# Two sparse mixers whose first four projection tiles are made from the unnormed residual, with the norm's factor multiplied onto their outputs

## What was changed

In both layers `modulated_norm` is replaced by a `LateFactor` whose scaled tiles are written over the free half of the residual (`h[:, :, 0:S]`), and whose small results use bank 4 instead of bank 1. The tiles a 0, a 1, g 0 and g 1 (m below N_LATE = 4) are projected from these scaled tiles. PE runs `late.sums` after tile 1 and `late.spread` after tile 2. ACT runs `late.scale` first (behind its wait for in_cleared), `late.root` after taking tile 1, `late.keep` after tile 2. DVE then multiplies the eight scaled tiles by the factor, giving u for the other tiles, for which PE waits ahead of tile 4; then it multiplies a and g by the factor. The g tiles are now only copied out; the sigmoid of both is one instruction on ACT after `take(4)`, and `convolve` waits for it.

```diff
-def sparse_mixer(K, R, layer, u, deps, k_ready, ahead):
+def sparse_mixer(K, R, layer, u, deps, late, ahead):
+    N_LATE = 4
...
             name, _ = tiles[m]
+            if m == N_LATE:
+                pe.wait_ge(sg["applied"].sem, at["applied"] + KT)
...
                     if m == 0:
-                        need(pe, k_ready(k))
+                        need(pe, late.gained(k))
                     K.arrived(pe, first[m] + k)
-                    mm = pe.matmul(K.bank(m % 2, S), K.block(first[m] + k), u[:, k, 0:S], start=(k == 0), stop=(k == KT - 1))
+                    mm = pe.matmul(K.bank(m % 2, S), K.block(first[m] + k), u[:, k, 0:S] if m >= N_LATE else late.out[:, k], start=(k == 0), stop=(k == KT - 1))
...
             project(m)
-            if m == 9:
+            if m == 1:
+                late.sums(pe)
+            elif m == 2:
+                late.spread(pe)
+            elif m == 9:
...
-            if name == "a":
-                ins = act.activation(ga[:, i, :], ps, ACT.Copy)
-            elif name == "g":
-                ins = act.activation(gs[:, i, :], ps, ACT.Sigmoid)
+            if name in ("a", "g"):
+                ins = act.activation((ga if name == "a" else gs)[:, i, :], ps, ACT.Copy)
...
+        late.scale(act)
         for m in range(len(tiles)):
             take(m)
-            if m == 12:
+            if m == 1:
+                late.root(act)
+            elif m == 2:
+                late.keep(act)
+            elif m == 4:
+                act.wait_ge(sg["applied"].sem, at["applied"] + KT + 1)
+                act.activation(gs, gs, ACT.Sigmoid).then_inc(sg["in_active"].sem, 1)
+            elif m == 12:
...
+        def scale():
+            need(dve, late.kept())
+            for k in range(KT):
+                dve.tensor_tensor(out=u[:, k, 0:S], in0=late.out[:, k], in1=late.factor, op=ALU.mult).then_inc(sg["applied"].sem, 1)
+            dve.wait_ge(sg["in_taken"].sem, at["in_taken"] + N_LATE)
+            for x in (ga, gs):
+                ins = dve.tensor_tensor(out=x, in0=x, in1=bc(late.factor, 1, 2), op=ALU.mult)
+            ins.then_inc(sg["applied"].sem, 1)
+
         def convolve():
-            dve.wait_ge(sg["in_taken"].sem, at["in_taken"] + 4)
+            dve.wait_ge(sg["in_active"].sem, at["in_active"] + 1)
...
         dve.wait_ge(sg["in_cleared"].sem, at["in_cleared"] + 1)
+        late.presum(dve)
+        late.invert(dve)
+        scale()
         convolve()
...
-            kr, _ = modulated_norm(K, h, S, S, plain("norm_mix_pre"), None, u2, [], tiles)
+            late = LateFactor(K, h, plain("norm_mix_pre"), h[:, :, 0:S], tiles, 4)
```

More of the change, by code:

```diff
@@ L1653, with __init__ @@
 class LateFactor:
-    def __init__(self, K, h, gain, out, src_ready):
-        self.K, self.h, self.gain, self.out, self.src_ready = K, h, gain, out, src_ready
+    def __init__(self, K, h, gain, out, src_ready, bank=1):
+        self.K, self.h, self.gain, self.out, self.src_ready, self.bank = K, h, gain, out, src_ready, bank
         counts = {"n_gained": KT, "squared": KT, "n_presummed": KT - 1, "summed": 1, "rooted": 1, "row_inverses": 1, "spread_inverses": 1, "n_factor": 1}
@@ L1691, in sums @@
         for t in range(S // P):
-            mm = pe.matmul(self.K.psum[:, 1, t:t + 1], self.total[:, t * P:t * P + P], self.K.c("ones")[:, 0:1], start=True, stop=True)
+            mm = pe.matmul(self.K.psum[:, self.bank, t:t + 1], self.total[:, t * P:t * P + P], self.K.c("ones")[:, 0:1], start=True, stop=True)
         mm.then_inc(self.sg["summed"].sem, 1)
@@ L1696, in root @@
         need(act, [self.hit("summed", 1)])
-        act.activation(self.K.token_root[:, 0:2], self.K.psum[:, 1, 0:2], ACT.Sqrt, bias=self.K.c("eps"), scale=1.0 / D).then_inc(self.sg["rooted"].sem, 1)
+        act.activation(self.K.token_root[:, 0:2], self.K.psum[:, self.bank, 0:2], ACT.Sqrt, bias=self.K.c("eps"), scale=1.0 / D).then_inc(self.sg["rooted"].sem, 1)
     def invert(self, dve):
@@ L1705, in spread @@
         for t in range(S // P):
-            mm = pe.transpose(self.K.bank(1)[:, t * P:t * P + P], self.K.token_inverse[:, t:t + 1].to_broadcast([P, P]), self.K.c("ident"))
+            mm = pe.transpose(self.K.bank(self.bank)[:, t * P:t * P + P], self.K.token_inverse[:, t:t + 1].to_broadcast([P, P]), self.K.c("ident"))
         mm.then_inc(self.sg["spread_inverses"].sem, 1)
@@ L1710, in keep @@
         need(act, [self.hit("spread_inverses", 1)])
-        act.activation(self.factor, self.K.bank(1, S), ACT.Copy).then_inc(self.sg["n_factor"].sem, 1)
+        act.activation(self.factor, self.K.bank(self.bank, S), ACT.Copy).then_inc(self.sg["n_factor"].sem, 1)
     def kept(self):
@@ L3005, in sparse_mixer @@
               "in_added": 8, "in_conv": 1, "in_pool": 1, "in_mean": 1, "in_centred": 1, "in_squared": 1, "in_variance": 1, "in_root": 1,
-              "in_normed": 1, "in_active": 1, "in_small": 1, "in_small_out": 1, "in_masks": 1, "in_meaned": 1}
+              "in_normed": 1, "in_active": 2, "in_small": 1, "in_small_out": 1, "in_masks": 1, "in_meaned": 1, "applied": KT + 1}
     sg = {n: K.counter(n) for n in counts}
@@ L3079, in small @@
         def small():
-            pe.wait_ge(sg["in_active"].sem, at["in_active"] + 1)
+            pe.wait_ge(sg["in_active"].sem, at["in_active"] + 2)
             pe.wait_ge(sg["in_relu"].sem, at["in_relu"] + 8)
@@ L3482, in plain @@
                 return lambda k, hf: K.v(name)[:, 8 * layer + k:8 * layer + k + 1]
-            kr, _ = modulated_norm(K, h, S, S, plain("norm_mix_pre"), None, u2, [], tiles)
+            late = LateFactor(K, h, plain("norm_mix_pre"), h[:, :, 0:S], tiles, 4)
             wo = OutProjection(R.mix2, [(0, 2), (2, 4)], 2, (R.arena[:, SPARSE_ATTENTION:],))
-            r = sparse_mixer(K, R, layer, u2, r, kr, wo.ahead)
+            r = sparse_mixer(K, R, layer, u2, r, late, wo.ahead)
             r, tiles = wo.run(plain("norm_mix_post"), r)
```

## The program it belongs to

```python
h = x
for i in range(2):
    a = rmsnorm(h, norm_mix_pre[i])
    u = jnp.einsum('bsd,de->bse', a, w_in[i])
    q, k, v, qi, ki, wi, u_conv, u_pool = jnp.split(u, IN_SPLITS, axis=-1)
    ...
    y_attn = dsa_sparse_attention(q, k, v, qi, ki, wi)
    y_conv = conformer_conv(u_conv, conv_dw[i], conv_b[i], conv_ln_g[i], conv_ln_b[i], conv_pw[i])
    y_pool = multiscale_pool(u_pool, pool_w[i], pool_scale[i])
    ...

def rmsnorm(x, g):
    y = xf * lax.rsqrt(jnp.mean(xf * xf, axis=-1, keepdims=True) + NORM_EPS)
    return (y * g.astype(jnp.float32)).astype(x.dtype)

def conformer_conv(u, conv_dw, conv_b, ln_g, ln_b, conv_pw):
    a, g = jnp.split(u, 2, axis=-1)
    y = a * jax.nn.sigmoid(g)
    y = depthwise convolution of y over 31 tokens, then layernorm, silu and a product with conv_pw
```

## The kernel as it stood

| | us |
|---|---|
| median of three runs | 2184.2 |
| the three runs | 2176.87, 2184.2, 2187.16 |
| span of the profiled execution | 2175.7 |
| mixer of layer 0, first projection matmul | at 1389.28 |
| mixer of layer 1, first projection matmul | at 1780.60 |

### One profiled run, no edit

One profiled execution on the slowest core, in us unless ns is written; L12 is line 12 of the kernel. 1 busy time (PEld: TensorE's weight loads), 2 busy tenths in 40 slices (PEclk: granted clock), 3 DMA queues, 4 the chain that ended last, 5 costly groups with the idle time before them and its releaser, 6 DMA issues.

```text
span 2175.7 us, 34560 instructions
## 1 busy us (share of the span) xinstructions
PE 2113.0 (97%) x14648; PEld 1501.3 (69%) x14648; DVE 1256.1 (58%) x2173; ACT 512.7 (24%) x1064; POOL 188.2 (9%) x180
## 2 busy tenths in 40 slices
PE   7999999999999999999999999999999999999998
PEld 4446767464788885457466995686895488769646
DVE  2664444567754547652356775585786428678743
ACT  2434333351300000022162000223210122421101
POOL 0004333000000000002100000002121000202100
PEclk9999999999999999999999999999999999999999
DMA  8122354404422224445203444333444433334441
GB/s 355 58 77 77 121 196 177 146 2 193 155 97 78 97 78 155 174 140 131 78 2 119 173 174 174 131 118 118 148 175 174 156 134 116 117 135 169 169 176 68
DMA packets 41672, 289.94 MB, mean 133 GB/s; under 512 B 5040, under 2 KB 6448, under 8 KB 7216
## 3 DMA queue, kind: packets, MB, share of 16 engines
q1 hardware_dynamic: 39344, 279.99, 35.2%
q0 software_dynamic: 1312, 3.15, 1.1%
q10 hardware_dynamic: 864, 4.61, 0.5%
HBM read 286.15 MB, written 1.05 MB: 132 GB/s over the span
## 4 chain that ended last, share of the span: by engine, by line
PE 89%; DVE 5%; ACT 3%; issue 2%; DMA 1%; ACTq 0%; DVEq 0%
PE banks L1036 22%; PE banks L1564 14%; PE banks L1845 12%; PE banks L3036 6%; PE banks L2377 6%; PE banks L417 5%; PE banks L2057 2%; PE banks L644 2%; PE banks L816 1%; PE banks L3030 1%; PE banks L455 1%; PE banks L831 1%; PE banks L822 1%; PE banks L852 1%; PE banks L2015 1%
## 5 line engine op out<-in xcount | busy, mean ns | idle before, releaser
L1036 PE MATMUL banks<-arena 128*128 128x512 f32 x392 | 186.2, 593 | 0.7 <-DVE arena L1901 0.5
L1036 PE MATMUL banks<-weight_ring,arena 128*128 128x512 f32 x338 | 156.8, 593 | 0.0
L1036 PEld LDWEIGHTS banks<-arena 128*128 128x128 f32 x392 | 74.0, 190 | 93.8 <-issue 92.4
L1564 PE MATMUL banks<-normed,weight_ring 128*128 128x128 f32 x1040 | 130.8, 276 | 2.3 <-ACT normed L575 1.2
L3036 PE MATMUL banks<-normed,weight_ring 128*128 128x256 f32 x576 | 130.7, 387 | 1.2 <-DVE normed L561 0.6
L2377 PE MATMUL banks<-normed,weight_ring 128*128 128x512 f32 x288 | 126.1, 593 | 0.0
L1564 PEld LDWEIGHTS banks<-normed,weight_ring 128*128 128x128 f32 x1040 | 123.2, 192 | 3.7 <-issue 2.9
L3036 PEld LDWEIGHTS banks<-normed,weight_ring 128*128 128x128 f32 x576 | 110.9, 194 | 18.7 <-issue 2.5
L1001 DVE TENSOR_TENSOR arena<-weight_ring 128x512 f32<-128x512 f32 x67 | 46.2, 690 | 130.9 <-PE banks L1036 130.8
L1564 PE MATMUL banks<-normed,arena 128*128 128x128 f32 x960 | 116.4, 275 | 2.1 <-DVE arena L1530 2.1
L1036 PEld LDWEIGHTS banks<-weight_ring,arena 128*128 128x128 f32 x338 | 63.5, 190 | 76.5 <-issue 75.7
(11 more groups left out here) (500 smaller groups left out, 3868.2 us busy)
## 6 DMA issues: line engine op xcount, KB each, us to landing
weight_ring<-in_weights SPq DMA_DIRECT2D x266, 1024.0 KB, 4.8
residual<-in_tokens ACTq DMA_DIRECT2D x1, 2048.0 KB, 15.0
mix<-in_rpb POOLq DMA_DIRECT2D x32, 64.0 KB, 3.6
constants<-in_const ACTq DMA_DIRECT2D x1, 1953.5 KB, 11.1
out<-residual SPq DMA_DIRECT2D x1, 1024.0 KB, 4.8
branch<-arena POOLq DMA_DIRECT2D x1, 512.0 KB, 5.1
normed<-in_ple POOLq DMA_DIRECT2D x1, 512.0 KB, 3.4
vector_params<-in_vectors ACTq DMA_DIRECT2D x1, 223.0 KB, 5.7
```

The costliest lines, as they stand in the source:

```text
L1036: return pe.matmul(self.bank[i], left, b, start=(p == 0), stop=(p == n - 1))
L1564: mm = pe.matmul(o, a[:, k * P:k * P + P], right[:, k], start=(k == 0), stop=(k == H - 1))
```

## On the chip

Change in run time: +0.38%.

The changed kernel takes 2187.87 us, median of 13 runs (2183.7 to 2191.27), beside 2177.92 for the kernel before on the same chip (13 runs, 2175.9 to 2187.16). The ratio is **1.0038** with a 95% interval of 1.0026 to 1.0049: some 8 us slower, 5.7 to 10.7. The profiled executions have spans of 2186.0 and 2175.7 us. The forecast, +5.2 us, had the sign and the place right and was 3 us short. The time on record, 2189.4 us, lies only 1.5 us above the measured median, and that is partly luck: it was built on 2184.2 us, the median of three runs of the kernel before, which is 6.3 us above the median of thirteen, and this hid the difference that was too small.

What follows compares the result with a forecast made beforehand. TensorE, busy for 97% of the span, was taken as the bound. Waits for the later convolution (+3.4 us) and one clock fall (+1.8) gave +5.2 us, put on the median of 2184.2: 2189.4 us, range 2179 to 2197.

Steps and rivals of the forecast that it cites:

- What bounds the kernel, and the start: Mixer start: TensorE, busy 97%, is the bound; first projection waits for POOL's MEMSET, starting 1.4 and 3.35 us earlier.
- From the start to the fifth tile: First projection to wi: 14.8 us, the wait on the products costing next to nothing, a lead of 0.5 and 2.4 us.
- The convolution: Mid-mixer: it starts 5.9 us after wi, behind the sigmoid, 4.3 and 2.75 us later than before.
- The sum of the waits: TensorE's delay at the second rotation: +2.7 us in layer 0 and +0.75 in layer 1, +3.4 in all.
- The clock: Layer 0's mixer start: TensorE's clock falls once behind 4.4 us of idle time, costing +1.8 us.
- the rival at +8.8: Clock falls in the mid-mixer waits for the convolution too, in each layer: +8.8 us, 2193.0; chance 0.17.
- a granted clock below 1 for more than a few us: TensorE's clock in the profile: one of three signs that would show the prediction wrong.
- The sigmoid is not held: Mid-mixer: without the wi tile holding the sigmoid, the convolution stays inside its slack: -2.9 us, 2181.3; chance 0.06.
- The start is not held: Mixer start: POOL doesn't hold it, so TensorE starts about 1.6 and 0.8 us earlier: +1.0, 2185.2; chance 0.05.
- The clock holds: All new gaps of TensorE: the clock does not fall in them: +3.4 us, 2187.6; chance 0.22.
- stays low through all four projections: Mixer start: the lower clock stays through four projections, 13.9 us becoming 27.8: 2201.5 us; chance 0.05.
- The drain behind a table load: Ahead of the sigmoid: ScalarE empties after the load, starting it 1.38 us later per layer: 2192.2 us; chance 0.01.

Runs made afterwards that it cites:

- e2: The changed kernel with ScalarE's wait for in_cleared (POOL's MEMSET) moved behind the gains and squares: ratio 1.0025 to the kernel before.
- e1: The changed kernel with the sigmoid of g one tile earlier, ahead of the fifth tile (wi): 2176.95 us, ratio 0.9993 to the kernel before.
- e4: The kernel before, old norm kept, with g tiles copied out and one sigmoid of both behind the evacuation of wi: ratio 1.0046 to the kernel before.
- e7: The changed kernel with the sigmoid one tile later, behind the evacuation of ki: 2197.56 us, ratio 1.0085 to the kernel before.
- e8: The changed kernel with keep-busy matmuls in the idle stretch at the mixer's start and in the mid-mixer waits: ratio 1.0013 to the kernel before.
- e6: The changed kernel with the sigmoid ahead of wi's evacuation and ScalarE's in_cleared wait behind the gains and squares, no keep-busy matmuls: ratio 0.9984 to the kernel before.
- e9: The changed kernel with earlier sigmoid, in_cleared wait moved back, keep-busy matmuls at the start and wi 128 columns wide: 2172.74 us, ratio 0.9973 to the kernel before.
- e10: The kernel before with the wi projection 128 columns wide in place of 16, alone: ratio 0.9990 to the kernel before.
- e11: The changed kernel with the wi projection 128 columns wide in place of 16, alone: ratio 1.0055 to the kernel before.

## Looking back

### Why the prediction was right, and where it was short

**What bounds the kernel, and the start: right.** The first projection came 0.81 and 0.79 us after the MEMSET's start (said: 0.90 and 0.86), released as the order said. e2 shows that this wait costs 1.6 and 0.8 us.

**From the start to the fifth tile: right.** In layer 1, where the clock held, wi starts 14.82 after the first projection; said was 14.8. VectorE's eight products took 2.77 us (said 2.8) and cost TensorE no wait worth the name.

**The convolution: right, and the cause of the loss.** It starts 5.95 and 5.96 us after wi (said 5.9), and the rotation follows 32.19 later (said 32.3). e1 shows that without this delay nothing is lost; e4 that this delay alone loses as much as the whole change; e7 that beyond the slack each microsecond counts in full. The sum of the waits was +2.7 and +0.75 at the rotation. Layer 1 had +0.62. Layer 0 had +5.03, which is the 2.7 and the cost of the clock's fall at the start, 2.5.

**The clock: the mis-sized term.** The prediction took one fall at the start of layer 0 at 1.8 us, the price of a fall in the earlier trace rows, and left the mid-mixer waits out of the likeliest case. The fall at the start lasted 6.9 us in place of 3.5 and cost 2.5 (wi at 17.34 after the first projection instead of 14.82): 0.7 short. Falls behind the mid-mixer waits cost 0.7 in layer 0 and 1.6 in layer 1: these were the rival at +8.8. Together 5.2 + 0.7 + 0.7 + 1.6 is 8.2; the mixers lost 7.9, and the ratio says 8.3. So the rival that the prediction gave 0.17 came nearest. The step that failed is the choice between the bounds: I had one idle stretch behind which the clock fell, at 2.25 us, and two new waits of about 2 and 1.3 us with thin work between them in each layer, and took them as harmless. e1, where the first of the two waits is gone, and e8, where both are filled for the most part, have no fall there; so the waits led to the two falls. One of the prediction's own signs of being wrong did appear, a granted clock below 1 for more than a few us: 6.9 at the start of layer 0.

**The rivals.** "The sigmoid is not held" fell by the rows above, and was right as a counterfactual only in its direction: e1 comes out level with before, not 2.9 us below. Only in layer 1 is its convolution inside the slack (18.17 after the MEMSET, against 18.81 before); in layer 0 the clock's fall at the start made it 3.7 us later than before, and TensorE waited for it. In layer 1 a fall of nearly 7 us behind wi took most of the lead. "The start is not held" was priced at +1.0 without a fall of the clock; in e2 the clock fell behind the 2.67 us that stayed idle, and the ratio is 1.0025, +5.4. "The clock holds" fell; "stays low through all four projections" too, it was back at 1397. The drain behind a table load does not show: the sigmoid followed 1.30 us after the load's start, 1412.83 to 1414.13.

### What to carry to other kernels

When a step is taken off one engine's path, look for the instruction that the move puts behind something else on its own engine: here a sigmoid, queued behind an evacuation that needed a whole further projection, cost some 10 us (the changed kernel against e1), while one tile earlier the kernel was level with the one before. A wait that cost nothing where it stood (POOL's clearing) may cost its full length when other work is written behind it. And a gap in TensorE's work has two prices, its length and the lower clock after it; how much of the second reaches the end depends on what follows, since a later wait may hide it.

### What the runs showed of the hardware

TensorE's granted clock fell to 0.50 of 2.4 GHz behind idle stretches of 4.3 and 2.7 us, behind pairs of waits (3.3 us, or 1.65 and 0.92 us) with small matmuls between and behind them, and behind a projection without any idle time whose matmuls move 16 columns each. It held behind a single wait of 0.92 us (e1, e6 and e9) and behind one of 1.61 us with the work around it filled up (e8).

Of the 20 wi projections of 16 columns in the ten profiles that have them, 15 were followed by a fall; of the six with 128 columns (e9, e10, e11) none was. The wide one took 0.1 us longer, though eight times as much is moved (the 32 weight loads of that projection alone take 3.65 us). The five thin ones without a fall are four of layer 0 that had a fall at the mixer's start shortly before (the changed kernel, e1, e6, e7), and layer 1 of e8.

A fall lasted about 3.4 or about 7 us, and once about 10 (e7, around its wait of 7.08 us in layer 0). The place of falls in shared code (attention, 1880 to 1888 in one profile and 1499 to 1503 in another) changed from execution to execution; one in attention lengthens that stage by 1.4 or 2.9 us. That alone makes two profiles of one kernel differ by several microseconds, and the change cost 8. Why the same code falls in one execution and not in another stays open.
